# The sum of the two gated branches in the B projections: from VectorE to GpSimd

## The edit

In each of the eight steps of the B projections the sum is issued by GpSimd in place of VectorE. A new semaphore, `product_ready`, tells GpSimd that the product is written; GpSimd also waits for the low half of the sum before (`merged_lo`), as VectorE did. `merged_ready` is raised by GpSimd. The reload of `h` stays behind the fourth sum, now between two of GpSimd's own instructions.

```diff
@@ semaphores
+        product_ready = sem("product_ready")
@@ block.gpsimd
-            pool.wait_ge(merged_ready, KD // 4)
-            pool.dma_start(h[:, :, :], spill).then_inc(h_loaded, 16)
+            for k in range(KD // 2):
+                if k == KD // 4:
+                    pool.wait_ge(merged_ready, KD // 4)
+                    pool.dma_start(h[:, :, :], spill).then_inc(h_loaded, 16)
+                both_gates = gt_lo if k < KD // 4 else gt_hi
+                q = 4 * k % KD
+                pool.wait_ge(product_ready, k + 1)
+                if k:
+                    pool.wait_ge(merged_lo, k)
+                nc.gpsimd.tensor_tensor(mgd[:, 2:4, :], mgd[:, 0:2, :], both_gates[:, q:q + 3:2, :], ALU.add)\
+                  .then_inc(merged_ready, 1)
@@ block.vector
                 wait_taken(dve, a)
                 dve.sem_inc(acc_taken[b + 1], 1)
+                dve.sem_inc(product_ready, 1)
                 if k:
                     merge_lo(k - 1)
                 if k + 2 < KD // 2:
                     split_lo(At(S_PB + k + 2), r_pb(k + 2), W_B)
-                if k:
-                    dve.wait_ge(merged_lo, k)
-                wait_taken(dve, a)
-                v.tensor_tensor(mgd[:, 2:4, :], mgd[:, 0:2, :], both_gates[:, q:q + 3:2, :], ALU.add)\
-                 .then_inc(merged_ready, 1)
```

## The program it belongs to

```python
merged = sigmoid(gate_a) * (o_a @ w_proj_a) + sigmoid(gate_b) * (o_b @ w_proj_b)
h = h + gate_m * (merged @ w_out)
```

## Baseline

| | us |
|---|---|
| median of three runs | 2687.14 (2687.06 to 2688.66) |
| the profiled run, its own time | 2686.34 |
| its span, first to last instruction | 2684.5 |
| TensorE busy | 2628.0 (98%) |
| VectorE busy | 1409.7 (53%) |
| ScalarE busy | 1053.3 (39%) |
| GpSimd busy | 22.5 (1%) |

### Its profile

How to read it: one execution, slowest core, us unless ns; L and a number is a source line. 1 busy time by engine, 2 the same in 40 slices (tenths; PEclk the granted TensorE clock), 3 DMA queues, 4 the chain that set the end, 5 groups by cost and what they waited for, 6 DMA issues and landing times.

```text
span 2684.5 us, 49412 instructions
## 1 busy us (share of the span) xinstructions
PE 2628.0 (98%) x21449; PEld 2472.4 (92%) x21449; DVE 1409.7 (53%) x1795; ACT 1053.3 (39%) x1086; POOL 22.5 (1%) x49
## 2 busy tenths in 40 slices
PE   7999999999999999999999999999999999999998
PEld 4889999999999789999989999899899999999997
DVE  3554455444455766655556554375644455444455
ACT  4343333333344433644424444343433333333443
POOL 0000000000000000000010000000000000000000
PEclk9999999999999999999999999999999999999999
DMA  9987755677755887433377565777666655545453
GB/s 398 381 316 265 257 186 191 248 255 264 253 188 187 290 311 274 141 126 111 110 276 266 217 218 206 276 255 270 235 209 232 212 186 191 194 175 185 152 189 129
DMA packets 130576, 605.58 MB, mean 226 GB/s; under 512 B 10464, under 2 KB 10720, under 8 KB 84336
## 3 DMA queue, kind: packets, MB, share of 16 engines
q1 hardware_dynamic: 125584, 582.06, 60.4%
q0 software_dynamic: 4256, 20.59, 2.0%
q10 hardware_dynamic: 576, 0.56, 0.1%
HBM read 590.55 MB, written 12.62 MB: 225 GB/s over the span
## 4 chain that ended last, share of the span: by engine, by line
PE 90%; DVE 4%; DMA 3%; ACT 2%; issue 1%; SPq 0%; DVEq 0%; ACTq 0%; POOLq 0%
PE acc L2101 47%; PE acc L2109 23%; PE acc L2392 4%; PE mp L2190 4%; PE acc L2397 2%; PE acc L2279 2%; DMA raw<-in_ada 2%; DVE wlo L1362 1%; PE mp L2086 1%; ACT whi L889 1%; PE acc L2304 1%; PE mp L2458 1%; PE mp L2463 1%; DMA h<-in_x 0%; PE mp L2168 0%
## 5 line engine op out<-in xcount | busy, mean ns | idle before, releaser
L1362 DVE TENSOR_TENSOR wlo<-raw,whi 128x2048 fp32r<-128x2048 f32 (+2 forms) x427 | 888.7, 2081 | 737.7 <-ACT whi L889 735.2
L889 ACT ACTIVATE whi<-raw 128x2048 fp32r<-128x2048 f32 (+2 forms) x427 | 743.8, 1742 | 495.3 <-PE acc L2109 391.1
L2101 PEld LDWEIGHTS acc<-xhi,whi 128*128 128x128 f32 x3808 | 477.0, 189 | 47.2 <-issue 46.3
L2101 PE MATMUL acc<-xhi,whi 128*128 128x264 f32 x3808 | 509.6, 287 | 1.1 <-ACT whi L889 0.6
L2101 PE MATMUL acc<-xlo,whi 128*128 128x264 f32 x3808 | 499.0, 284 | 0.0
L2109 PE MATMUL acc<-xhi,wlo 128*128 128x264 f32 x3808 | 498.5, 284 | 0.0
L2101 PEld LDWEIGHTS acc<-xlo,whi 128*128 128x128 f32 x3808 | 476.2, 188 | 0.0
L2109 PEld LDWEIGHTS acc<-xhi,wlo 128*128 128x128 f32 x3808 | 475.7, 188 | 0.0
L2109 PE MATMUL acc<-uhi,wlo 128*128 128x264 f32 x1408 | 191.7, 284 | 0.0
L2101 PE MATMUL acc<-uhi,whi 128*128 128x264 f32 x1408 | 190.7, 283 | 0.0
L2101 PE MATMUL acc<-ulo,whi 128*128 128x264 f32 x1408 | 190.1, 283 | 0.0
(11 more groups left out here) (388 smaller groups left out, 1954.2 us busy)
## 6 DMA issues: line engine op xcount, KB each, us to landing
raw<-in_up SPq DMA_DIRECT2D x160, 1024.0 KB, 4.8
raw<-in_ada SPq DMA_DIRECT2D x144, 1024.0 KB, 7.9
raw<-in_down SPq DMA_DIRECT2D x128, 704.0 KB, 4.0
raw<-in_win SPq DMA_DIRECT2D x69, 1024.0 KB, 6.4
raw<-in_wgate SPq DMA_DIRECT2D x32, 1024.0 KB, 4.8
blk<-in_up SPq DMA_DIRECT2D x16, 1024.0 KB, 7.8
raw<-in_wout SPq DMA_DIRECT2D x16, 1024.0 KB, 5.0
raw<-in_wproj SPq DMA_DIRECT2D x24, 512.0 KB, 4.8
```

What stands on the lines that cost most here:

```text
L889: act.activation(whi[:, s.slot(SPLIT), 0:width], raw[:, r.slot(RAW), 0:width], ACT.Copy)\
L1362: v.tensor_tensor(wlo[:, s.slot(SPLIT), 0:width], raw[:, r.slot(RAW), 0:width], whi[:, s.slot(SPLIT), 0:width].bitcast(F32), ALU.subtract)\
L2101: mm(dst, whi[:, b, (tile + k) * P:(tile + k + 1) * P], x[part], start=starts and part == 0 and k == 0, stop=False)
```

## Forecast, written ahead of the run

The B projections were taken as bound by a cycle through VectorE containing the add, 3.51 us a step against TensorE's 2.91. Longer steps moved the last four tiles from 1784.45 to 1789.15: 2687.14 + 4.7 = 2691.8 us, range 2686.0 to 2697.0.

## Timing with the edit

The edit hardly moved the run time (+0.19%).

| | before | after |
|---|---|---|
| median of 20 runs, us | 2687.08 (2683.32 to 2690.60) | 2690.91 (2688.57 to 2693.73) |
| ratio, 95% interval | | 1.0019 (1.0012 to 1.0025) |
| profiled run, us | 2686.34 | 2692.84 |
| its span, us | 2684.5 | 2691.0 |

The kernel became slower by 0.19%, some 3.2 to 6.7 us by the interval; the forecast was +4.7 us. The two profiled runs differ by more, 6.5 us, and the first thing to do is to find where. The page shows what moved: VectorE lost its eight adds of 0.70 us, 5.6 us, and is busy for 1406.2 us where it was 1409.7; GpSimd went from 22.5 to 39.2 us, 16.7 us for the same eight adds.

The account below looks back on a forecast made before the run.

Parts of the forecast that it names:

- my own chain: B projections: low half, weight split, then GpSimd's add follow one another; last four tiles 4.7 us later; chance 0.50.
- hand-over from GpSimd to the next product: After each add in the B projections: 0.05 us allowed for GpSimd handing over to the waiting engine.
- product to low, for the added semaphore instruction: On VectorE ahead of each sum's low half: 0.05 us allowed for one more semaphore instruction.
- What an add costs: GpSimd's sum of 528 columns: 1.16 us if held, 1.29 if free, within bounds of 0.64 and 2.93 us.
- Where it lies: GpSimd's add waits for VectorE's weight split to end, since it wakes only after the split has begun; +0.07 us.
- add(0) and split(2): First sum and panel 2's weight split compete; whichever is first, the other follows, next product starting at about 1758.15.
- The 0.35 us at low(3): Low half of the sum of B panel 3: loses 0.35 us beside the DMA that GpSimd issues then.
- Four steps of 4.16: Four further B projection steps, forecast at 4.13 us each where a step took 3.51 before.
- GpSimd's wake-up in step 6: B panel 6, which has no weight split: GpSimd wakes 0.30 us after the preceding low half and adds for 1.29.
- Rival A: No exclusion: add and weight split run side by side, steps about 3.3 us, last tiles 1.1 us earlier; chance 0.12.
- Rival B: Dear hand-overs: GpSimd's end to a waiting engine costs 0.30 us, not 0.05, at eight adds; +6.7 us; chance 0.28.
- Rival C: TensorE's granted clock falls to 0.50 after a longer stop ahead of the first output panel; +6.3 us; chance 0.07.

Follow-up runs that it names:

- split_psum: Changed kernel, with the low-half subtraction of B panels 2 to 7 reading one operand from PSUM (values not the reference's): 2687.62 us, 1.0006 of the kernel before.
- late_reload: Kernel before, with GpSimd's reload of h issued one add later: 2689.70 us in one run, stage 33.14 us.
- double_add: Changed kernel, with GpSimd making each sum twice, first into a spare tile: 2705.10 us, 1.0069 of the kernel before.
- later_on_vector: Kernel before, with two pairs of product and sum tiles and high and low copies one step later, adds kept on VectorE: 2686.17 us, ratio 0.9997.
- two_pairs: Changed kernel with two pairs of product tiles and of sum tiles, used in turn: 2690.34 us, 1.0013 of the kernel before.
- one_step_later: Changed kernel with two pairs of product and sum tiles, and high and low copies taken one step later: 2686.55 us, 0.9997 of the kernel before.

## Looking back

### Why the prediction was right

The forecast was my own chain, +4.7 us by the shift of the walk's last four tiles; measured were +4.49 (and +3.8 by the medians). Step by step, with after's times less the 1.93 us by which its stage began later:

| | predicted | measured |
|---|---|---|
| free add | 1.29 | 1.32 |
| held add, end behind the split's end | 1.16 | 1.18 |
| hand-over from GpSimd to the next product | 0.05 added | 0.11 in all, 0.10 on VectorE before: 0.01 added |
| product to low, for the added semaphore instruction | 0.05 added | 1.02 where 0.93 was: 0.09 added |
| step | 4.13 | 4.16 |
| add(1) ends | 1762.14 | 1761.85 |
| add(5) ends | 1779.01 | 1778.50 |
| add(6) ends | 1782.43 | 1782.17 |
| add(7) ends | 1787.63 | 1787.39 |
| last four tiles start | 1789.15 | 1788.94 |

**What an add costs.** This was the uncertain term, 0.64 to 2.93 us, and it was settled by reading the 0.71 us of the small sum as a wait and a rest, 0.05 us and 2.1 ns a column. Both halves held: 1.18 us behind the release, and a held duration that is longer by the hold. Scaling the whole record to 2.93 us would have given +18.9.

**Where it lies.** That the add can't start before the split, and so begins only at its end, was right in every step with a split but the first, where the two competed and the add came first. split_psum shows it as cause: with the hold gone, 0.84 us a step go too. The Trainium skill's statement, "SBUF — State Buffer", section "SBUF: two separate sides", that a VectorE instruction with two SBUF inputs and a GpSimd instruction that reads SBUF exclude each other, agrees with both directions here (2.17 and 2.18 us) and with split_psum.

**Terms that were mis-sized.** Their sum is -0.21 us at the last tiles. (1) Where add(0) and split(2) competed, I took the split's 1.22 us behind the add; the split, held, ended 1.09 behind the add's end, and product(1) came at 1757.81 in place of 1758.15: -0.34. (2) The 0.35 us at low(3), which I put down to the reload's issue and carried over, did not occur: low(3) had the usual gap, and late_reload shows that the issue was never its cause. This was the one step read wrongly: a delay of unknown cause had been given one by its neighbour in time. (3) Four steps of 4.16: +0.12. (4) GpSimd's wake-up in step 6 took 0.51 us (low(5) ends at 1782.27, the add starts at 1782.78), not 0.30: +0.21. The rest are hundredths, +0.15 in all. The misses cancel in part, -0.69 against +0.48; that the sum came as near as 0.21 us is luck to that extent.

**Rival A**, no exclusion, is refuted by the same rows. Its price was right in kind: split_psum is a kernel in which it holds, with a step of 3.32 (I gave 3.3) and a stage of 33.07, next to before's; it doesn't reach the -1.1 us that I gave A, and its last add, which still stood still beside the output panel's split, took 1.9 us more than a free one.

**Rival B**, dear hand-overs, did not come: ScalarE started 0.04 us after the add's end (1763.78 to 1763.82) and VectorE 0.11, which is 0.01 more than behind an add of its own; I had taken 0.05 more, and B decided only from another 0.08 on. The wake-up in the other direction took longer, 0.15 to 0.51 us, but in a step with a split it is hidden under the hold.

**Rival C**, the clock, happened and cost nothing. The stop ahead of the walk grew to 1.81 us (I expected about 2.1), and a window of the kernel after shows the clock:

```profile
1784.00:1788.00 4.00, 4.00 (x22) 3.97 (x21) 3.48 (x3) 2.46 (x2) 2.02 (x2) 0.57 0.29 123
```

The granted clock was 0.57 on the mean of this window: most of it at 1.2 of 2.4 GHz. But the walk's low part needs the output panel's split, which ended at 1788.14; the slow high part was over at 1788.2, just then. At full speed it would have waited for the same split. In double_add and later_on_vector the clock fell where nothing covered it, and cost 1.5 us behind the stage in the one and 1.3 in the walk's low part alone in the other.

### What to carry to other kernels

Before an elementwise instruction goes to GpSimd, look at what VectorE does at that moment: beside an instruction with two SBUF operands it gained nothing here and put GpSimd's longer add (1.32 us free, 0.70 on VectorE) on the chain (+0.65 us a step), while beside one with a PSUM operand the same instruction shortened VectorE's step by 0.4 us. No kernel here was measured to be faster than the one before. An engine's busy total doesn't tell the two apart; the duration of the held instruction does, since it is recorded longer than the free one's. And give a small unexplained delay no cause for being beside something; leave it in the sum as open, or test it.

### What the hardware showed that I had not expected

- The hold works to both sides, and a held instruction of VectorE ended sooner behind the release than its own length: 0.56 us behind the add's end for 528 columns (1.81 us recorded in two_pairs), 1.09 for 1024 columns (2.18 us recorded), where they usually take 0.71 and 1.22.
- A VectorE product with one operand in PSUM ran beside a GpSimd add at 0.69 us, and a split with one operand in PSUM beside an add at 1.22, the add at 1.33: neither lost anything.
- GpSimd's wake-up on a semaphore of VectorE varied within one kernel: a recorded start 0.15 us after low's end for most adds (0.14 in split_psum, where they weren't held), 0.24 after the product for the first add, 0.51 for add(6). The last has company: 0.49 for add(6) in split_psum, and 0.51 for the first add of step 4 in double_add, whose add(6) has 0.15. So one wake-up in a kernel took 0.35 us more, about as much as the late low on VectorE. What sets it was not tested.
- TensorE's stops of 1.81, 2.11 and 2.33 us (after, double_add, later_on_vector) were followed by windows with a granted clock of 0.57, 0.59 and 0.50. After the two stops of one_step_later, 1.32 and 1.26 us long, it stayed at 1.00. The length of the stop alone doesn't decide: double_add has three of 2.39, 2.39 and 2.40 us, which end at 1766.91, 1777.98 and 1783.52, and the clock fell to 0.50 behind the first and the last, while it stayed at 1.00 behind the second (1778 to 1782).
